# Seven-product blocks of a float32 decoder step: sums formed in PSUM by matmuls that continue on negated copies, with a weight ring filled by half units

### Which function is being tuned?

```python
def swiglu(h, wg, wu, wd):
    return (jax.nn.silu(h @ wg) * (h @ wu)) @ wd
...
for i in range(DEPTH):
    xp = xp + 0.5 * swiglu(rmsnorm(xp, norm_ffn1[i]), w_ffn1_gate[i], w_ffn1_up[i], w_ffn1_down[i])
    ...  # latent attention (i = 0) or short convolution (i = 1)
    xp = xp + 0.5 * swiglu(rmsnorm(xp, norm_ffn2[i]), w_ffn2_gate[i], w_ffn2_up[i], w_ffn2_down[i])
```

### What was edited?

Same tiles, same kinds, same numbers of matmuls. The seven products of a block now add up in PSUM: gate and up of a tile have four banks (`slots`, in turn 0 to 3 and 4 to 7), m2 continues on m1's bank, and m6, m5, m3 and m4 continue on banks into which ScalarE has written a negated copy of the bank before (`seed_b`, `seed_c`, `seed_d`), as their first matmul doesn't clear the bank. ScalarE keeps m7 in up_t (`keep_m7`), and VectorE adds it to both halves of up (`sum_up`), which is all that is left of its sums. Signs of two mixed operands change for it. The orders that were written out are made from one list of products in places (`PLACES`): the products of two neighbouring blocks are interleaved, an engine goes through the places one by one, and the cast for place i+6 is issued at place i (`due`), by halves except for pairs of a plain tile. Empty places (None) keep the list's length fit for the ring. In a first chunk the list is g1 g2 u1 u2 for tiles 1 and 2, then m1(3) m7(3) m6(3) m2(3) m1(4) m5(3) m4(3) m7(4) m3(3) m6(4) m2(4) m5(4) m4(4) m3(4) and so on; every chunk ends with m6(9) m2(9) m1(10) m5(9) m4(9) m7(10) m6(10) m3(9) m5(10) m2(10) m3(10) m4(10), places 50 to 61. The casts of tile 1 and 2 and the mixed operands at the start of a first chunk keep their order up to the casts for place 8.

```diff
+        def products(kinds, pads):
+            out = []
+            for x, kind in enumerate(kinds, 1):
+                ahead = kinds[x:x + 1] == "S"
+                if kind == "C":
+                    out += [(x, "g1"), (x, "g2"), (x, "u1"), (x, "u2")]
+                    out += [(x + 1, "m1"), (x + 1, "m7")] * ahead
+                    continue
+                if x == 1:
+                    out += [(1, "m1"), (1, "m7")]
+                if x == len(kinds) and kinds[x - 2] == "S":
+                    out[-1:] = [(x, "m6"), (x - 1, "m3"), (x, "m5"), (x, "m2"), (x, "m3"), (x, "m4")]
+                elif ahead:
+                    out += [(x, "m6"), (x, "m2"), (x + 1, "m1"), (x, "m5"), (x, "m4"), (x + 1, "m7"), (x, "m3")]
+                else:
+                    out += [(x, "m6"), (x, "m2"), (x, "m5"), (x, "m4"), (x, "m3")]
+                out += [None] * pads.count(x)
+            return out
...
+        def due(c, i):
+            return [g for g in groups(c) if i + RING <= g[0] + g[1] - 1 < i + RING + size(c, i)]
...
+            def gate_end(self):
+                return max(self.at("m3"), self.at("m2")) if self.kind == "S" else self.at("g2")
+            def up_end(self):
+                return self.at("m4") if self.kind == "S" else self.at("u2")
+            def hid_at(self):
+                n, g, u = len(PLACES[self.c]), self.gate_end(), self.up_end()
+                return min(g + size(self.c, g), n - 1) if g > u else u
...
+        def part_hi(act, ch, i, n=1):
+            c = ch % 2
+            x, name = PLACES[c][i]
+            tl = Tile(ch, x)
+            if name in SUM:
+                act.wait_ge(sums_made, 4 * tl.b + SUM[name])
+            else:
+                tl.loaded(act, 1 if name[0] == "u" or name == "m4" else 0)
+            last = i + n
+            if last <= 2:
+                if tl.p:
+                    act.wait_ge(part_used, tl.p)
+            elif last <= RING:
+                act.wait_ge(unit_used, tl.uc + (1 if last <= 4 else 2))
+            else:
+                act.wait_ge(part_used, tl.p + last - RING)
+            nc.scalar.copy(ring(HI, i, n), part_of(tl, name, n)).then_inc(part_hi_made, size(c, i, n))
...
+            for place, entry in enumerate(PLACES[c]):
+                if entry is None:
+                    continue
+                tl, name = Tile(ch, entry[0]), entry[1]
+                done = size(c, place)
+                if name in ("g1", "m1"):
+                    gate_free(tl)
+                elif name in ("u1", "m7"):
+                    up_free(tl)
+                if name == "m7":
+                    pe.wait_ge(mix_ready, KH * (at + 1))
+                elif name in ("m6", "m2"):
+                    pe.wait_ge(bc_seeded, 2 * tl.b + B_SEEDED)
+                elif name in ("m5", "m4"):
+                    pe.wait_ge(bc_seeded, 2 * tl.b + C_SEEDED)
+                elif name == "m3":
+                    pe.wait_ge(d_seeded, 2 * tl.b + D_SEEDED)
+                pe.wait_ge(part_lo_made, tl.end(name))
...
+                elif name == "m1":
+                    half_product(tl.gate, place, tokens(hh, 0, 0), tokens(hl, 0, 0)).then_inc(part_used, done)
+                elif name == "m2":
+                    half_product(tl.gate, place, tokens(hh, KH, 0), tokens(hl, KH, 0), False).then_inc(part_used, done)
+                elif name == "m3":
+                    half_product(tl.gate + 1, place, tokens(hh, KH, 1), tokens(hl, KH, 1), False).then_inc(part_used, done)
+                elif name == "m4":
+                    half_product(tl.up, place, mix(mh, 3), mix(ml, 3), False).then_inc(part_used, done)
+                elif name == "m5":
+                    half_product(tl.gate + 1, place, mix(mh, 0), mix(ml, 0), False).then_inc(part_used, done)
+                elif name == "m6":
+                    half_product(tl.up, place, mix(mh, 1), mix(ml, 1), False).then_inc(part_used, done)
                 else:
...
+                    half_product(tl.up + 1, place, mix(mh, 2), mix(ml, 2)).then_inc(part_used, done)
...
-                        pe.wait_ge(added, last.adds + (U_MADE, GATE_MADE, UP_MADE, UP_MADE)[m])
                         if m == 0:
+                            pe.wait_ge(gate_scaled, t0 + CHUNK)
                             pe.wait_ge(hid_done, t0 + CHUNK - 1)
+                        else:
+                            pe.wait_ge(hid_made, t0 + CHUNK)
...
+            def seed_b(tl):
+                act.wait_ge(part_used, tl.end("m1"))
+                if tl.x > 1:
+                    act.wait_ge(hid_made, t0 + tl.x - 1)
+                else:
+                    act.wait_ge(x_part, KD * (at + 2))
+                nc.scalar.mul(ps[:, tl.up, 0:HALF], ps[:, tl.gate, 0:HALF], -1.0).then_inc(bc_seeded, 1)
+            def seed_c(tl):
+                act.wait_ge(part_used, tl.end("m6"))
+                nc.scalar.mul(ps[:, tl.gate + 1, 0:HALF], ps[:, tl.up, 0:HALF], -1.0).then_inc(bc_seeded, 1)
+            def seed_d(tl):
+                act.wait_ge(part_used, tl.end("m5"))
+                act.wait_ge(d_seeded, 2 * tl.b + M7_KEPT)
+                nc.scalar.mul(ps[:, tl.up + 1, 0:HALF], ps[:, tl.gate + 1, 0:HALF], -1.0).then_inc(d_seeded, 1)
+            def keep_m7(tl):
+                act.wait_ge(part_used, tl.end("m7"))
+                if tl.b > 1:
+                    act.wait_ge(up_summed, tl.b - 1)
+                nc.scalar.copy(up_t[:, tl.b % 2 * HALF:(tl.b % 2 + 1) * HALF], ps[:, tl.up + 1, 0:HALF]).then_inc(d_seeded, 1)
...
+            for place, entry in enumerate(PLACES[c]):
+                if entry is None or c == 0 and place < 4:
+                    continue
+                tl, name = Tile(ch, entry[0]), entry[1]
+                if name == "m1":
+                    seed_b(tl)
+                elif name == "m6":
+                    seed_c(tl)
+                elif name == "m5":
+                    seed_d(tl)
+                elif name == "m7":
+                    keep_m7(tl)
+                casts(place)
+                for x in range(2 if c == 0 else 1, CHUNK):
+                    if Tile(ch, x).gate_end() == place:
+                        gate_silu(x)
+                if place == count - 5:
+                    act.wait_ge(part_used, tl.p + count - 4)
+                    split_hi(act, Unit(uc + 2), DOWN[0] * P)
+                elif place == count - 3:
+                    act.wait_ge(part_used, tl.p + count - 2)
+                    split_hi(act, Unit(uc + 3), DOWN[1] * P)
+                for x in range(2 if c == 0 else 1, CHUNK):
+                    if Tile(ch, x).hid_at() == place:
+                        round_hid(x)
...
+            def sum_up(tl):
+                dve.wait_ge(part_used, tl.end("m4"))
+                dve.wait_ge(d_seeded, 2 * tl.b + D_SEEDED)
+                m7 = up_t[:, tl.b % 2 * HALF:(tl.b % 2 + 1) * HALF]
+                o = ps[:, tl.up:tl.up + 2, 0:HALF]
+                nc.vector.tensor_tensor(o, o, m7.unsqueeze(1).to_broadcast([P, 2, HALF]), ALU.add).then_inc(up_summed, 1)
...
+            made = None
+            for place, entry in enumerate(PLACES[c]):
+                if entry is None or c == 0 and place < 4:
+                    continue
+                tl, name = Tile(ch, entry[0]), entry[1]
+                for x in range(2 if c == 0 else 1, CHUNK):
+                    if Tile(ch, x).gate_end() == place:
+                        scale_gate(x)
+                if name == "m4":
+                    sum_up(tl)
+                for x in range(2 if c == 0 else 1, CHUNK):
+                    if Tile(ch, x).hid_at() == place:
+                        hid(x)
+                        made, at_place = x, place
+                if made is not None and at_place < place:
+                    hid_rest(made)
+                    made = None
+                casts(place)
+                if place == count - 5:
+                    split_lo(dve, Unit(uc + 2), DOWN[0] * P)
+                elif place == count - 3:
+                    split_lo(dve, Unit(uc + 3), DOWN[1] * P)
+            hid_rest(made)
```

More of the change, by code:

```diff
@@ new lines, in build, with size, pair @@
+        PLACES = [products(k, p) for k, p in zip(KINDS, PADS)]
+        for places in PLACES:
+            assert len(places) % RING == 2 and places[-1]
+        def size(c, i, n=1):
+            while i + n < len(PLACES[c]) and PLACES[c][i + n] is None:
+                n += 1
+            return n
+        def pair(c, i):
+            here = PLACES[c][i]
+            after = PLACES[c][i + 1] if i + 1 < len(PLACES[c]) else None
+            return bool(here and after and i % 2 == 0 and here[0] == after[0] and here[1] + after[1] in ("g1g2", "u1u2"))
@@ L512, in build, with groups @@
+        def groups(c):
+            return [(i, 2 if pair(c, i) else 1) for i, place in enumerate(PLACES[c])
+                    if place and not (i and pair(c, i - 1))]
+        def due(c, i):
```

(24 more changed lines are left out.)

462 lines of the change are left out of this document (126 added, 336 removed).

### What did one profiled run look like?

How to read it: one execution, slowest core, us unless ns; L and a number is a source line. 1 busy time by engine, 2 the same in 40 slices (tenths; PEclk the granted TensorE clock), 3 DMA queues, 4 the chain that set the end, 5 groups by cost and what they waited for, 6 DMA issues and landing times.

```text
span 2420.8 us, 47136 instructions
## 1 busy us (share of the span) xinstructions
PE 2369.2 (98%) x18561; PEld 2302.9 (95%) x18561; DVE 1543.7 (64%) x2361; ACT 986.7 (41%) x1926; POOL 344.5 (14%) x226
## 2 busy tenths in 40 slices
PE   7999999998999999999999999999999999999998
PEld 7999999865999999989999999999999999999998
DVE  7855865565555555547865767864765666874773
ACT  5422433464555555534432434432433224432431
POOL 1412410000000000000412410312310000321320
PEclk9999999999999999999999999999999999999999
DMA  4324324210211111203323323323333333323322
GB/s 129 101 85 116 89 83 126 90 40 23 62 39 47 47 44 44 62 12 95 97 85 107 96 84 102 94 86 108 96 89 104 88 91 90 92 86 115 88 88 79
DMA packets 373257, 199.76 MB, mean 83 GB/s; under 512 B 31680, under 2 KB 369686, under 8 KB 373064
## 3 DMA queue, kind: packets, MB, share of 16 engines
q1 hardware_dynamic: 372884, 197.03, 28.2%
q10 hardware_dynamic: 180, 0.11, 0.0%
HBM read 194.27 MB, written 2.87 MB: 81 GB/s over the span
## 4 chain that ended last, share of the span: by engine, by line
PE 90%; DVE 5%; ACT 2%; issue 2%; DMA 0%; SPq 0%; DVEq 0%; ACTq 0%; POOL 0%; POOLq 0%
PE ps L1960 16%; PE ps L412 15%; PE ps L416 15%; PE ps L414 15%; PE ps L733 7%; PE ps L734 7%; PE ps L735 7%; PE ps L1886 1%; PE ps L1749 1%; PE ps L1774 1%; PE ps L1898 1%; ACT sq L2244 1%; PE ps L1889 1%; PE ps L1773 1%; PE ps L1492 0%
## 5 line engine op out<-in xcount | busy, mean ns | idle before, releaser
L401 DVE TENSOR_TENSOR w_lo<-raw,w_hi 128x512 fp32r<-128x512 f32 (+2 forms) x200 | 202.9, 1015 | 345.4 <-ACT w_hi L395 340.3
L395 ACT CAST w_hi<-raw 128x512 fp32r<-128x512 f32 (+2 forms) x200 | 174.1, 870 | 465.8 <-PE ps L416 412.8
L412 PE MATMUL ps<-g_hi,w_hi 128*128 128x260 f32 x1408 | 284.5, 284 | 0.3
L416 PE MATMUL ps<-g_hi,w_lo 128*128 128x260 f32 x1408 | 283.7, 283 | 0.0
L414 PE MATMUL ps<-g_lo,w_hi 128*128 128x260 f32 x1408 | 283.3, 283 | 0.0
L629 POOL TENSOR_TENSOR wsum<-raw 128x512 f32<-128x512 f32 x52 | 71.5, 1374 | 1204.2 <-DMA raw<-in_w_ffn_up 868.0
L412 PE MATMUL ps<-h_hi,w_hi 128*128 128x260 f32 x1168 | 236.3, 283 | 3.7 <-DVE h_lo L2596 2.2
L416 PE MATMUL ps<-h_hi,w_lo 128*128 128x260 f32 x1168 | 234.9, 283 | 0.0
L414 PE MATMUL ps<-h_lo,w_hi 128*128 128x260 f32 x1168 | 234.7, 282 | 0.0
L2007 ACT ACTIVATE ksq<-ps 128x384 f32<-128x384 f32 (+1 forms) x384 | 146.8, 456 | 196.8 <-PE ps L1960 196.8
L412 PEld LDWEIGHTS ps<-g_hi,w_hi 128*128 128x128 f32 x1408 | 216.9, 188 | 1.1 <-issue 1.1
(11 more groups left out here) (416 smaller groups left out, 5987.5 us busy)
## 6 DMA issues: line engine op xcount, KB each, us to landing
raw<-in_w_ffn_gate SPq DMA_DIRECT2D x88, 512.0 KB, 3.9
raw<-in_w_ffn_up SPq DMA_DIRECT2D x88, 512.0 KB, 4.0
raw<-in_w_ffn_down SPq DMA_DIRECT2D x64, 448.0 KB, 3.8
raw<-in_w_ffn_down SPq DMA_DIRECT2D x64, 256.0 KB, 2.7
cache<-in_cache_latent SPq DMA_DIRECT2D x128, 128.0 KB, 2.0
raw<-in_w_conv_in SPq DMA_DIRECT2D x24, 512.0 KB, 3.8
raw<-in_w_o_attn SPq DMA_DIRECT2D x8, 512.0 KB, 4.3
cache<-in_cache_krope SPq DMA_DIRECT2D x128, 32.0 KB, 1.8
```

The source lines that it names most:

```text
L395: nc.scalar.copy(w_hi[:, un.half, 0:n] if dst is None else dst, src).then_inc(unit_hi_made, 1)
L401: nc.vector.tensor_tensor(w_lo[:, un.half, 0:n], src, w_hi[:, un.half, 0:n], ALU.subtract).then_inc(unit_lo_made, 1)
L412: nc.tensor.matmul(o[b], hi, mh[:, x0 + b * HALF:x0 + (b + 1) * HALF], start=start, stop=False)
L416: mm = nc.tensor.matmul(o[b], lo, mh[:, x0 + b * HALF:x0 + (b + 1) * HALF], start=False, stop=stop)
```

### How long did it take before?

| | us |
|---|---|
| median of three timed runs | 2426.34 |
| lowest and highest | 2421.64, 2434.91 |
| span of the profiled execution, first to last instruction | 2420.8 |
| TensorE busy / VectorE / ScalarE / POOL, of that span | 2369.2 / 1543.7 / 986.7 / 344.5 |
| granted TensorE clock, mean | 0.995 |

### Did it help?

The edit cost 0.65% of the run time.

The changed kernel takes 2449.65 us (median of five runs, 2441.37 to 2451.8) against 2426.34; the ratio is 1.0065, 95% interval 1.0043 to 1.0087. It is slower by about 0.6%, as forecast, and inside the range. That ratio is not the quotient of these two medians, which are 23.3 us apart (1.0096): the median of before is the lowest measured of that kernel, and in the later lots of runs it was 2432.33 to 2434.22, by which 2449.65 is 1.0063 to 1.0071. The profiled execution is the fastest of the five; it took 2441.37 us with a span of 2439.6, 18.8 us above the span of before.

What follows compares the result with a forecast made beforehand. TensorE, busy for 98% of the span, was taken as the bound, so only its waits and clock count; 1.5 (first seeds) + 6.0 (clock) + 7.1 (chunk ends) = 14.6 us gave a 2441 us median, range 2421 to 2456.

Steps and rivals of the forecast that it cites:

- First seed in the first chunks: Tile 3 of each ffn's first chunk: third product waits for seed_b, queued behind tile 2's rounding; +1.5 us in all.
- S: Time anchor in each ffn's first chunk: end of the third mixing group; third product forecast at S+11.1.
- Clock: TensorE's clock falls behind the four seed_b waits: 2.6 us for each of two, 0.4 for the others; +6.0 us.
- Chunk ends: Eight down-stage entries: TensorE waits 0.96 us for tile 10's scaling, behind the second down unit's residual; net +7.1 us.
- Middle of the chunks: Rounds inside chunks: seeds have cover, 0.76 us left at the tightest; cost 0.
- has five products (7.2 us) of cover: Weight ring: a cast may start when the product six places back is done, covering its 0.62 + 0.69 us.
- rival (d): A wait in every pair, seed_c behind the silu, VectorE's cast slowed beside POOL; +12 us, 2453 us; chance 0.13.
- The sum: Whole kernel: first seeds, clock and chunk ends together add 14.6 us, 2441 us for the median, 0.6% slower.
- VectorE's busy time: Sign of a right forecast, whole kernel: VectorE's busy time down by 100 to 150 us.
- Rival (e): The clock falls at the chunk ends too; 2447 us; chance 0.07.
- The rule of the Trainium skill: Small idle times between matmul groups cycling PSUM banks can lower the clock repeatedly; at eight chunk ends 6.4 us more.

Runs made afterwards that it cites:

- e3_seedb: Changed kernel with tile 3's first seed, in each ffn's first chunk, moved in ScalarE's order to right behind tile 2's silu; ratio 1.0004 to the kernel before, span 2430.3.
- e4_pool: Changed kernel with GpSimd starting its sums for tiles 6 and 9 only after VectorE's residual for tile 5 or 8; ratio 1.0017 to the kernel before, span 2431.8.
- e2_pads: Changed kernel with first chunks' two empty places per pair moved from behind the pair to its middle; ratio 1.0048 to the kernel before, span 2431.0.
- e6_seed2: Changed kernel with one more ScalarE pass of 252 columns in front of each seed; span 2454.8.
- e8_rest: Changed kernel with seed, empty places and chunk-end scaling reordered, plus VectorE's tile 1 remainder behind mixed remainders and casts; ratio 0.9948 to the kernel before, span 2418.0.
- e9_rest_late: Changed kernel with seed, empty places and chunk-end scaling reordered, plus VectorE's tile 1 remainder behind tile 2's scaling; ratio 0.9958 to the kernel before, span 2420.6.

### Why was the prediction right, and where it was not?

- **First seed in the first chunks**: right in place and size. The third product starts at S+11.0, and e3_seedb takes the wait away by order alone. The term came out as -0.5 us instead of +1.5. About 0.7 us of the difference is ffn0, where S itself came 0.6 us earlier against TensorE, 0.3 is ffn1, and most of the rest lies in the products behind the third.
- **Clock**: +3.4 instead of +6.0 in the profiled execution. I took 2.6 us a fall from one stretch of 27 matmuls, and 0.8 from a window that showed 2.5 us of the other; that fall goes from 49.2 to 52.6 us and is 15 matmuls and 1.5 us, the usual size. Whether a fall comes behind a wait of 2 us differs between executions of the same code. Four such falls, as in the second execution, are 5.9 us: right by luck of the sum.
- **Chunk ends**: right in mechanism, wait 0.94 us against 0.96. The term was 8.2 against 7.1: the second chunks lose 1.17 each, the first ones 0.87, since before lost 0.3 in these.
- **Middle of the chunks**: the seeds cost nothing, as said; the pairs are even 0.1 us shorter each.
- **The step that failed** is "has five products (7.2 us) of cover" for "0.62 + 0.69 us". It counts six ring places as six products. In a first chunk two places behind each pair are empty, and a cast of 1024 columns needs two slots: two products are left, 2.9 us, against 0.3 for a seed in front, 1.0 for the cast and 2.1 for the residual, which meets a GpSimd add. That made 8.7 us, of which e4_pool gives 7.1 to the meeting and 1.6 to the cover. The prediction let VectorE meet GpSimd at tile 3 and in rival (d) only.
- **The sum**: its terms were off by -2.0, -2.6, +8.7, -2.4, +1.1 and +1.4 us. That 14.6 stands so near to 18.8 is in part luck, and the two medians lie 23.3 apart.
- **VectorE's busy time** fell by 40.6 us and not by 100 to 150: remainder and residuals now often start while a sum of GpSimd runs (remainder L1036 averages 1.30 us where L1017 before took 0.74, 50 us in all, and the residuals of the ring, now mostly by halves, take 51 us more). ScalarE's rose by 78 (forecast 75).
- **Rival (e)**, clock falls at the chunk ends: no; all eight ends at 1.00 in the changed kernel's two executions, and no fall at them in e2_pads, e3_seedb, e4_pool and e6_seed2, which have these waits too. The rule of the Trainium skill weighed in the prediction would have cost 6.4 us more, and the measurement decides against it here.

### What carries over to other kernels?

When a ring has empty places, count the cover of a cast in products that really run, and for a wide cast from the last of its slots. An operation that TensorE waits for belongs in front of its engine's casts and remainders, where these have slack: three turns of order, with not an instruction less, made 1% here. Look where the thing that is put back lands: e8_rest lost 3.6 us because a residual of 0.7 us came 0.4 us behind the start of a GpSimd add. Where a wait names one of several producers, move it and see.

### What was not expected of the hardware?

- The same code ran 7 to 9 us longer in its second execution. In the attention stage that is 7.1 us (before) and 5.7 us (changed), from stretches in which TensorE is at 1.2 GHz, without a longer wait there (10 us at 0.51; in the first trace 530 to 538 us at 1.00). Differences under 0.4% need the clock read beside them.
- ScalarE passes of 42 columns start 0.09 us apart, where one of 252 takes 0.28 us of its queue.
- A VectorE pass with two SBUF inputs that starts while a GpSimd add runs ends 0.55 us (512 columns), 0.56 (520) or 1.08 us (1024, 33 of 40) behind the end of that add; one that starts first takes its 0.68, 0.69 or 1.23 us, and the add then ends 1.15 us behind it. So the price is a little less than what is left of the other's instruction, up to 1.1 us for a pass of VectorE here, and where VectorE starts first it pays nothing, as m6's residual in e9_rest_late.
